# mLSTM in two chunks of 256 tokens instead of four of 128, attention weights transposed by row blocks behind two signals

## The chip, the cores and the metric

The kernel runs on one core of a Trainium2 chip. The metric is the device time of one execution in microseconds (us), as the median of several runs. All data is fp32. Two kinds of matmul occur: on tiles declared `float32r` ("fp32r" below), which the program issues as one matmul instruction each, and on plain fp32 tiles, for which the trace shows two instructions each, called two passes here. The trace writes "f32" for the operands of both kinds.

## The reference

One layer of a hybrid encoder, for 512 prompt tokens and 32 tokens of a running stream (544 columns in all, kept transposed: features on partitions, tokens along the free dimension).

- RMS norm, then one input projection of 2048 features to 8 attention heads (q, k, v), 8 mLSTM heads (q, k, v, output gate) and two gate values for each mLSTM head.
- Attention: for each head two softmax maps over keys of the same or an earlier 64-token group, weights `a = p1 - lambda * p2`, output `a @ v`, norm.
- mLSTM: per head a matrix memory C and a vector n. With gates `ig`, `lf` and `b = cumsum(lf)` inside a chunk, `d[t,s] = exp(b[t] - b[s] + ig[s] - m[t])` for s <= t, the numerator is `w_inter * q C + ((q k^T) * d) v`, the denominator `w_inter * q n + sum_s (q k^T) * d`, and the chunk's end gives the next C, n and the running maximum m. The reference uses chunks of 64; the result is the same for every chunk length up to rounding.
- Output projection, residual, RMS norm, squared-ReLU MLP with 8192 hidden units, residual.

## The kernel before, in words

`build` writes one instruction stream for each engine by hand; semaphores connect them. TensorE is the engine that all others feed.

**Stages.** Stage 1 is the input projection: 57 units (`U_GATES`, then 7 for each head: MK, MQ, K, Q, V, MV, MO). A unit is 16 weight tiles in four quarters, each tile in three fp32r products (high part by high part, high by low, low by high) over two halves of 272 columns: 96 matmuls of 272 columns (L706). Stage 2 is the output projection of the same form, stage 3 the MLP (L955), whose weights are combined by Strassen-like sums. Each quarter of weights is split into high and low by ScalarE (L1069) and VectorE (L1571), in a ring of four.

**The work of a head between units.** While the projection of head h runs, the work on head h-1 is done in 12 pieces (`post(p)` on TensorE, L735, ScalarE, L1147, and VectorE, L1686). On TensorE a piece stands after the second and after the fourth quarter of a unit (`unit`, L711); for the last head the pieces stand between quarters of the output projection (L930 to L933). Between two pieces TensorE so has 48 matmuls of the projection. The pieces that matter here, in their order:

- `transpose_weights` (L770): the four products k q of a 128-token chunk of the mLSTM (L773, to `pp[:, 3]`), the one of the 32 stream tokens (L775), a wait for `weights_ready`, and the ten 128x128 blocks of the attention weights transposed (L781), column block by column block.
- `values` (L785): attention weights by v (L792, L793), and `kw_tok` by `v_aug`, the new part of the state of each chunk (L797) and of the stream (L799).
- `sample_scores` (L802).
- `mlstm` (L812): for each chunk the old state by q (L817) and v by the decayed scores (L818), added in the same PSUM columns; the same for the stream (L820, L821), then the sum of the denominators (L731) that releases `h_done`.
- `sample_transpose`, `sample_values` (L837), `sample_out`, `ms_att`.

Around them ScalarE computes the exponentials of the decay for each chunk (`decay_exps`, L1208) and of the scores (`soft`, L1220); VectorE adds the causal mask to the decay (L1776), forms the attention weights in four row blocks (L1804, L1811; one signal after the last), multiplies k q by the decay (L1818, L1819), splits the transposed weights (L1822, L1824), carries the state from chunk to chunk (L1839, each step waits for the one before through `own`), scales q by the weight of the old state (L1844) and forms the denominators (L1852). The gates of all heads are prepared once in the prologue on 8 partitions: running sums and running maxima in pieces of one chunk (L1645, L1655) and their exponentials (L1143, L1144). `rows_dram` gives each head its rows of M, weight and floor back; only the values in them depend on the chunk length.

Of the kernel before, what the change touches and what calls it, by code (L numbers as in the profile page):

```python
# [15 lines left out]
HEADS, DK, DQK = 8, 128, 64  # L16
# [32 lines left out]
PAD = CONV_W - 1  # L49
UW = T + 2 * PAD  # L50
# [15 lines left out]
SAMPLE_KQ = 256 + P  # L66
# [26 lines left out]
DVE_LINKS = 29  # L93
# [67 lines left out]
def build(nc, xT, wstream, wpairs, smalls, kcT, vc, c0, yT, k_out, v_out, st_out, m_out, conv_out):  # L161
# [3 lines left out]
    with ctx:  # L165
# [108 lines left out]
        with phase_a:  # L274
            def sa(name, shape, dt=f32):
                return phase_a.enter_context(nc.sbuf_tensor(name, shape, dt))
# [31 lines left out]
            decay = sa("decay", [P, T])  # L308
            wi_row, en_row = sa("wi_row", [P, T]), sa("en_row", [P, T])
            squares = (tmp[0], tmp[1], decay, wi_row)  # L310
            state = sa("state", [P, NCH + 1, DK + 1])
# [21 lines left out]
            m_end, nm_end = sa("m_end", [HEADS, 2]), sa("nm_end", [HEADS, NCH + 1])  # L333
# [191 lines left out]
            def _(pool):  # L525
# [54 lines left out]
                def store_head(p):  # L580
                    pool.wait_ge(qk_ready, (p + 1).v)
                    dma_after_waits(k_out[bass.ds(p.v, 1)].rearrange("a p n -> p (a n)"), k_T[:], kv_stored)
                    nc.gpsimd.memset(q_lo[64:128, 0, :].bitcast(f32), 0.0)
                    nc.gpsimd.memset(q_lo[0:64, 1, :].bitcast(f32), 0.0).then_inc(q_lo_cleared, 1)
                    pool.dma_start(v_out[bass.ds(p.v, 1)].rearrange("a p n -> p (a n)"), v_T[:]).then_inc(kv_stored, 16)
                    pool.wait_ge(state_ready, (p + 1).v)
                    dma_after_waits(st_out[bass.ds(p.v, 1)].rearrange("a s p n -> p (a s) n"),
                                    state[:, NCH - 1:NCH + 1, :], st_stored)
# [112 lines left out]
            def _(pe):  # L701
# [33 lines left out]
                def post(p):  # L735
# [324 lines left out]
            def _(act):  # L1060
# [75 lines left out]
                def gates_weights_stage():  # L1136
# [3 lines left out]
                    for c in range(NCH + 1):  # L1140
                        lo, hi = c * P, min(T, (c + 1) * P)
                        prev = 0.0 if c == 0 else (m[0:HEADS, lo - 1:lo] if c < NCH else sm[0:HEADS, S_M0:S_M0 + 1])
                        nc.scalar.activation(wi[0:HEADS, lo:hi], M[0:HEADS, lo:hi], ACT.Exp, scale=-1.0, bias=prev)  # L1143
                        nc.scalar.activation(tmp[1][0:HEADS, lo:hi], g[0:HEADS, lo:hi], ACT.Exp, bias=nm_end[:, c:c + 1])  # L1144
                    nc.scalar.activation(tmp[0][0:HEADS, :], m[0:HEADS, :], ACT.Exp, scale=-1.0).then_inc(gates_exp, 1)

                def post(p):  # L1147
# [57 lines left out]
                    def decay_exps():  # L1205
                        act.wait_ge(decay_sum, (p + 1).v)
                        for c in range(NCH):
                            nc.scalar.activation(decay[:, c * P:(c + 1) * P], decay[:, c * P:(c + 1) * P], ACT.Exp,  # L1208
                                                 scale=-1.0, bias=g_col[:, c, bass.ds(p.v, 1)])
# [346 lines left out]
            def _(dve):  # L1556
# [79 lines left out]
                def gates_scan_stage():  # L1636
# [6 lines left out]
                    for c in range(NCH + 1):  # L1643
                        lo, hi = c * P, min(T, (c + 1) * P)
# [4 lines left out]
                def gates_max_stage():  # L1649
                    z, b, g, M, m = (gates[i][0:HEADS, :] for i in (1, 3, 0, 4, 5))  # L1650
                    link(nc.vector.tensor_tensor(g, g, b, ALU.subtract))
                    for c in range(NCH + 1):
                        lo, hi = c * P, min(T, (c + 1) * P)
                        prev = 0.0 if c == 0 else (m[:, lo - 1:lo] if c < NCH else sm[0:HEADS, S_M0:S_M0 + 1])
# [31 lines left out]
                def post(p):  # L1686
# [86 lines left out]
                    def decay_exponents():  # L1773
                        dve.wait_ge(rows_loaded, ((p + 1) * 48).v)
                        for c in range(NCH):
                            nc.vector.tensor_tensor(decay[:, c * P:(c + 1) * P], decay[:, c * P:(c + 1) * P], causal[:], ALU.add)  # L1776
# [21 lines left out]
                    def s4():  # L1798
# [14 lines left out]
                        last.then_inc(weights_ready, 1)  # L1813

                    def s5():
# [3 lines left out]
                        nc.vector.tensor_tensor(decay[0:DEC, SEQ:T], pp[0:DEC, 2, SAMPLE_KQ - DEC:SAMPLE_KQ], decay[0:DEC, SEQ:T],  # L1819
                                                ALU.mult).then_inc(pt_ready, 1)  # L1820
# [9 lines left out]
                    def s6():  # L1830
# [11 lines left out]
                        nc.vector.scalar_tensor_tensor(out=state[:, NCH, :], in0=c0_sb[:], scalar=wi_row[:, T - 1:T],  # L1842
                                                       in1=pp[:, 2, DK + 1:2 * (DK + 1)], op0=ALU.mult, op1=ALU.add)
                        nc.vector.tensor_tensor(mq_T[:, P:SEQ], mq_T[:, P:SEQ], wi_row[:, P:SEQ], ALU.mult)  # L1844
# [5 lines left out]
                        for c in range(1, NCH):  # L1850
                            s = slice(c * P, (c + 1) * P)
                            last = nc.vector.scalar_tensor_tensor(out=den[:, s], in0=mq_T[:, s], scalar=state[:, c - 1, DK:DK + 1],  # L1852
                                                                  in1=decay[:, s], op0=ALU.mult, op1=ALU.add)
# [550 lines left out]
```

## Time and profile before

| what | value |
|---|---|
| time, median of 3 runs (lowest, highest) | 2382.41 us (2381.94, 2382.99) |
| time of the profiled execution | 2382.16 us |
| its span, first to last instruction | 2380.6 us |
| TensorE busy (share of the span) | 2369.5 us (100%) |
| weight loads busy | 2359.5 us (99%) |
| VectorE busy | 1816.6 us (76%) |
| ScalarE busy | 1111.4 us (47%) |
| GpSimd busy | 300.8 us (13%) |

"Busy" is the time in which at least one instruction of the engine is in flight. A matmul overlaps its successor, so the duration of one (289 ns) is far more than the distance to the next, which the chain of waits shows (48 of them in 6.00 us). In the rows below a line of the chain is: start in us, length in us, engine, tile written, line, count. A line of a timeline is: start, length, engine, line, operation, tiles, shape, count, and in brackets idle time before it. A line of the instruction groups is: line, engine, operation, tiles, shape, count, then busy us, mean ns of one, idle before.

### The profile page before, as it was taken

To read this page: it belongs to the slowest core of one execution; us is meant where nothing else is said; L and a number is where in the kernel's file an instruction comes from. 1 tells how busy PE (TensorE), PEld (TensorE's weight loads), DVE (VectorE), ACT (ScalarE), POOL (GpSimd) and SP (SyncE) were. 2 spreads that over 40 slices of the span, in tenths; PEclk is the share of its full clock that TensorE was granted. 3 is DMA by queue.
4 is the path that set the end of the run, shared out by engine and by line. 5 is a ranking of instruction groups with operands and counts; after the bars stand their busy time and mean duration, and the time that the engine had idled before them with its cause. 6 is when DMAs were issued, how large, how long until landed. Compare 5 with 4: busy or idle time off the path is not lost.

```text
span 2380.6 us, 48572 instructions
## 1 busy us (share of the span) xinstructions
PE 2369.5 (100%) x18882; PEld 2359.5 (99%) x18882; DVE 1816.6 (76%) x2678; ACT 1111.4 (47%) x1764; POOL 300.8 (13%) x397
## 2 busy tenths in 40 slices
PE   8999999999999999999999999999999999999999
PEld 8999999999999999999999999999999999999999
DVE  7477776777767775497878877878988888888887
ACT  5345454554545553364444444444544444444443
POOL 1000000000000100012222122222211110011110
DMA  5324323232332524424434444434856656666654
GB/s 185 114 83 123 106 86 102 84 118 86 110 110 84 170 83 136 136 106 147 155 140 145 142 145 152 155 141 144 294 167 179 173 162 168 172 183 177 176 162 124
DMA packets 116115, 334.77 MB, mean 141 GB/s; under 512 B 13048, under 2 KB 20856, under 8 KB 116000
## 3 DMA queue, kind: packets, MB, share of 16 engines
q1 hardware_dynamic: 88352, 222.14, 28.7%
q0 software_dynamic: 26208, 106.60, 15.4%
q10 hardware_dynamic: 1440, 4.47, 0.5%
q8 instruction: 75, 1.23, 0.2%
q14 instruction: 40, 0.33, 0.0%
HBM read 274.07 MB, written 59.09 MB: 140 GB/s over the span
## 4 chain that ended last, share of the span: by engine, by line
PE 97%; DVE 2%; issue 0%; DMA 0%; ACT 0%; SPq 0%; DVEq 0%; ACTq 0%
PE psum L955 53%; PE psum L706 35%; PE psum L874 1%; PE psum L994 1%; PE psum L731 1%; PE psum L1002 1%; PE psum L998 1%; DVE forms_lo L1978 1%; PE psum L792 1%; PE psum L808 0%; PE psum L746 0%; DVE wp_lo L1964 0%; PE psum L837 0%; PE psum L765 0%; PE psum L763 0%
## 5 line engine op out<-in xcount | busy, mean ns | idle before, releaser
L706 PE MATMUL psum<-act_tiles,w_hi 128*128 128x272 f32 x4544 | 758.4, 289 | 0.0
L955 PE MATMUL psum<-forms_hi,wp_lo 128*128 128x272 f32 x3416 | 711.3, 288 | 0.0
L955 PE MATMUL psum<-forms_hi,wp_hi 128*128 128x272 f32 x3416 | 709.1, 287 | 1.1 <-DVE wp_lo L1964 1.1
L955 PE MATMUL psum<-forms_lo,wp_hi 128*128 128x272 f32 x3416 | 709.8, 287 | 0.0
L706 PEld LDWEIGHTS psum<-act_tiles,w_hi 128*128 128x128 f32 x4544 | 643.0, 188 | 2.8 <-issue 0.2
L955 PEld LDWEIGHTS psum<-forms_lo,wp_hi 128*128 128x128 f32 x3416 | 541.6, 189 | 0.0
L955 PEld LDWEIGHTS psum<-forms_hi,wp_hi 128*128 128x128 f32 x3416 | 537.5, 188 | 1.6 <-DVE wp_lo L1964 1.5
L955 PEld LDWEIGHTS psum<-forms_hi,wp_lo 128*128 128x128 f32 x3416 | 535.3, 188 | 0.0
L706 PE MATMUL psum<-act_tiles,w_lo 128*128 128x272 f32 x2272 | 468.7, 288 | 0.0
L1342 ACT ACTIVATE wp_hi<-ws 128x1024 fp32r<-128x1024 f32 x244 | 259.3, 1063 | 437.9 <-PE psum L955 230.2
L1964 DVE TENSOR_TENSOR wp_lo<-ws,wp_hi 128x1024 fp32r<-128x1024 f32 x244 | 303.9, 1246 | 112.2 <-ACT wp_hi L1342 107.7
L706 PEld LDWEIGHTS psum<-act_tiles,w_lo 128*128 128x128 f32 x2272 | 355.8, 189 | 0.0
L1342 ACT ACTIVATE wp_hi<-wa 128x1024 fp32r<-128x1024 f32 x183 | 194.3, 1062 | 267.1 <-PE psum L955 257.8
L1571 DVE TENSOR_TENSOR w_lo<-w_raw,w_hi 128x512 fp32r<-128x512 f32 x288 | 195.5, 688 | 148.9 <-ACT w_hi L1069 147.6
L1069 ACT ACTIVATE w_hi<-w_raw 128x512 fp32r<-128x512 f32 x288 | 176.5, 627 | 275.8 <-PE psum L706 268.4
L1964 DVE TENSOR_TENSOR wp_lo<-wa,wp_hi 128x1024 fp32r<-128x1024 f32 x183 | 223.3, 1220 | 37.7 <-ACT wp_hi L1342 37.7
L675 POOL DMA_DIRECT2D out_yT<-cbuf x62 | 52.2, 842 | 562.4 <-DVE cbuf L2126 513.7
L643 POOL TENSOR_TENSOR hid<-hid 128x272 f32<-128x272 f32 x32 | 37.1, 1159 | 508.2 <-ACT hid L1440 508.2
L1992 DVE TENSOR_TENSOR ws<-wa 128x1024 f32<-128x1024 f32 x61 | 74.9, 1228 | 1.2 <-DMA wa<-in_wpairs 1.2
L2223 DVE TENSOR_TENSOR forms_lo<-hid,forms_hi 128x544 fp32r<-128x544 f32 (+1 forms) x93 | 75.6, 813 | 0.0
L1998 DVE TENSOR_TENSOR ws<-wa,ws 128x1024 f32<-128x1024 f32 x61 | 74.3, 1218 | 0.2
L2006 DVE TENSOR_TENSOR ws<-ws,wa 128x1024 f32<-128x1024 f32 x61 | 74.3, 1218 | 0.0
(363 smaller groups left out, 2294.0 us busy)
## 6 DMA issues: line engine op xcount, KB each, us to landing
wa<-in_wpairs SPq DMA_DIRECT2D x248, 512.0 KB, 3.7
w_raw<-in_wstream SPq DMA_DIRECT2D x291, 256.0 KB, 2.7
hidden_forms<-hid POOLq DMA_DIRECT2D x32, 952.0 KB, 4.0
hid<-hidden_forms POOLq DMA_DIRECT2D x31, 952.0 KB, 8.7
out_yT<-cbuf POOLq DMA_DIRECT2D x62, 272.0 KB, 6.4
form_raw<-hidden_forms SPq DMA_DIRECT2D x7, 1088.0 KB, 8.4
res<-in_xT POOLq DMA_DIRECT2D x16, 272.0 KB, 3.9
kc_sb<-in_kcT POOLq DMA_DIRECT2D x8, 512.0 KB, 5.3
```

The lines of the kernel that those rows point to most:

```text
L643: nc.gpsimd.tensor_tensor(h[:, 2, :], h[:, 0, :], h[:, 7, :], ALU.subtract).then_inc(term_ready, 1)
L675: pool.dma_start(yT[:, bass.ds((o * 2 + n).v, 1), :].rearrange("p a t -> p (a t)"), cbuf[:, n, :, :].rearrange("p b t -> p (b t)"), accum_ ...
L706: last = nc.tensor.matmul(out[0:m, half, :], w[:, w_slot, col:col + m], x[:, half * HB:(half + 1) * HB], start=start and n_ == 0, stop=sto ...
L955: return nc.tensor.matmul(BANKS[i], weights[:, w, s], form[:, k, :], start=STARTS[i] and k == 0 and n_ == 0, stop=k == HALF - 1 and n_ == ...
L1069: nc.scalar.activation(w_hi[:, slot, :], w_raw[:, slot, :], ACT.Copy).then_inc(hi_ready, 1)
L1342: nc.scalar.activation(wp_hi[:, SLOT[i], :], src, ACT.Copy).then_inc(wp_hi_ready, 1)
L1571: nc.vector.tensor_tensor(w_lo[:, slot, :], w_raw[:, slot, :], w_hi[:, slot, :].bitcast(f32), ALU.subtract).then_inc(lo_ready, 1)
L1964: nc.vector.tensor_tensor(wp_lo[:, SLOT[i], :], src, wp_hi[:, SLOT[i], :].bitcast(f32), ALU.subtract).then_inc(wp_lo_ready, 1)
L1992: nc.vector.tensor_tensor(ws[:, S_1, :], wa[:, A21, :], wa[:, A22, :], ALU.add).then_inc(s1_ready, 1)
L1998: nc.vector.tensor_tensor(ws[:, S_2, :], wa[:, A11, :], ws[:, S_1, :], ALU.add).then_inc(s2_ready, 1)
L2006: nc.vector.tensor_tensor(ws[:, S_2, :], ws[:, S_2, :], wa[:, A12, :], ALU.add).then_inc(s4_ready, 1)
L2223: nc.vector.tensor_tensor(forms_lo[:, lo:lo + f.stop - f.start, s, :], hid[:, b, f, :], forms_hi[:, f, s, :].bitcast(f32), ALU.subtract).t ...
```

## The change

The mLSTM works in `NM = 2` chunks of `MW = 256` tokens. A chunk of 256 has three 128x128 blocks of scores: the first 128 keys against all 256 queries, and the second 128 keys against the second 128 queries. The latter stand in a new tile `decay_2` of 2 x 128 columns.

- Gates (prologue): the loops over chunks run 3 times (256, 256, 32 columns) instead of 5.
- `transpose_weights`: for each chunk one product of 256 and one of 128 columns instead of two of 128; the product of the stream tokens moves behind the states in `values`. The transposes run row block by row block; `weights_ready` is signalled after the third and after the fourth row block, and TensorE waits for the first ahead of row block 0 and for the second ahead of row block 3.
- `values`: the four state products have the same shape; each two are added in one PSUM region.
- `mlstm`: one product of the old state with 256 columns instead of three with 128, two of v by `decay` with 256 columns and two by `decay_2` with 128 instead of four with 128.
- ScalarE, VectorE: masks, exponentials, states, q scaling and denominators follow the new chunks; the state chain is one step instead of three, and `DVE_LINKS`, the number of steps of a head in which VectorE waits for itself, is 27 instead of 29.

```diff
@@ transpose_weights
-                        for c in range(NCH):
-                            nc.tensor.matmul(pp[:, 3, c * P:(c + 1) * P], mk_T[:, c * P:(c + 1) * P],
-                                             mq_T[:, c * P:(c + 1) * P], start=True, stop=True)
-                        nc.tensor.matmul(pp[:, 2, SAMPLE_KQ - P:SAMPLE_KQ], mk_ident[:, CS:CS + P], mq_T[:, CW - P:CW],
-                                         start=True, stop=True)
-                        pe.wait_ge(weights_ready, (p + 1).v)
-                        for j in range(NCH):
-                            for i in range(j, NCH):
+                        for c in range(NM):
+                            first, second = slice(c * MW, c * MW + P), slice(c * MW + P, (c + 1) * MW)
+                            nc.tensor.matmul(pp[:, 3, c * MW:(c + 1) * MW], mk_T[:, first],
+                                             mq_T[:, c * MW:(c + 1) * MW], start=True, stop=True)
+                            nc.tensor.matmul(pp[:, 2, MW + c * P:MW + (c + 1) * P], mk_T[:, second], mq_T[:, second],
+                                             start=True, stop=True)
+                        for i in range(NCH):
+                            if i in (0, NCH - 1):
+                                pe.wait_ge(weights_ready, (p * 2 + (1 + i // (NCH - 1))).v)
+                            for j in range(i + 1):
@@ values
                         for c in range(NCH):
-                            o = c * (DK + 1) if c < 3 else 512
-                            nc.tensor.matmul(pp[:, 1 + o // 512, o % 512:o % 512 + DK + 1], kw_tok[:, c, :], v_aug[:, c, :],
-                                             start=True, stop=True)
+                            o = c // 2 * (DK + 1)
+                            nc.tensor.matmul(pp[:, 1, o:o + DK + 1], kw_tok[:, c, :], v_aug[:, c, :],
+                                             start=c % 2 == 0, stop=c % 2 == 1)
+                        nc.tensor.matmul(pp[:, 3, 0:P], mk_ident[:, CS:CS + P], mq_T[:, CW - P:CW], start=True, stop=True)
@@ mlstm
-                        for c in range(NCH):
-                            o = pp[:, 0, c * P:(c + 1) * P]
+                        for c in range(NM):
+                            whole = slice(c * MW, (c + 1) * MW)
                             if c:
-                                nc.tensor.matmul(o, state[:, c - 1, 0:DK], mq_T[:, c * P:(c + 1) * P], start=True, stop=False)
-                            nc.tensor.matmul(o, v_aug[:, c, 0:DK], decay[:, c * P:(c + 1) * P], start=(c == 0), stop=True)
+                                nc.tensor.matmul(pp[:, 0, whole], state[:, c - 1, 0:DK], mq_T[:, whole], start=True, stop=False)
+                            nc.tensor.matmul(pp[:, 0, whole], v_aug[:, 2 * c, 0:DK], decay[:, whole], start=(c == 0), stop=False)
+                            nc.tensor.matmul(pp[:, 0, c * MW + P:(c + 1) * MW], v_aug[:, 2 * c + 1, 0:DK],
+                                             decay_2[:, c * P:(c + 1) * P], start=False, stop=True)
@@ ScalarE, decay_exps
+                        for c in range(NM):
+                            whole, second = slice(c * MW, (c + 1) * MW), slice(c * P, (c + 1) * P)
+                            nc.scalar.activation(decay[:, whole], decay[:, whole], ACT.Exp,
+                                                 scale=-1.0, bias=g_col[:, 2 * c, bass.ds(p.v, 1)])
+                            nc.scalar.activation(decay_2[:, second], decay_2[:, second], ACT.Exp,
+                                                 scale=-1.0, bias=g_col[:, 2 * c + 1, bass.ds(p.v, 1)])
@@ VectorE, weights and k q times decay
-                        last.then_inc(weights_ready, 1)
+                            if i >= NCH - 2:
+                                last.then_inc(weights_ready, 1)
...
                         nc.vector.tensor_tensor(decay[:, 0:SEQ], pp[:, 3, :], decay[:, 0:SEQ], ALU.mult)
-                        nc.vector.tensor_tensor(decay[0:DEC, SEQ:T], pp[0:DEC, 2, SAMPLE_KQ - DEC:SAMPLE_KQ], decay[0:DEC, SEQ:T],
-                                                ALU.mult).then_inc(pt_ready, 1)
+                        nc.vector.tensor_tensor(decay_2, pp[:, 2, MW:MW + NM * P], decay_2, ALU.mult).then_inc(pt_ready, 1)
@@ VectorE, s6: states, q scaling, denominators
+                        nc.vector.tensor_tensor(decay[0:DEC, SEQ:T], pp[0:DEC, 3, P - DEC:P], decay[0:DEC, SEQ:T], ALU.mult)
                         own(nc.vector.tensor_copy(state[:, 0, :], pp[:, 1, 0:DK + 1]))
-                        for c in range(1, NCH):
-                            src = pp[:, 1, c * (DK + 1):(c + 1) * (DK + 1)] if c < 3 else pp[:, 2, 0:DK + 1]
-                            own(nc.vector.scalar_tensor_tensor(out=state[:, c, :], in0=state[:, c - 1, :],
-                                                               scalar=wi_row[:, (c + 1) * P - 1:(c + 1) * P], in1=src,
-                                                               op0=ALU.mult, op1=ALU.add))
+                        for c in range(1, NM):
+                            nc.vector.scalar_tensor_tensor(out=state[:, c, :], in0=state[:, c - 1, :],
+                                                           scalar=wi_row[:, (c + 1) * MW - 1:(c + 1) * MW],
+                                                           in1=pp[:, 1, c * (DK + 1):(c + 1) * (DK + 1)],
+                                                           op0=ALU.mult, op1=ALU.add)
...
+                        for c in range(1, NM):
+                            s = slice(c * MW, (c + 1) * MW)
+                            own(nc.vector.scalar_tensor_tensor(out=den[:, s], in0=mq_T[:, s], scalar=state[:, c - 1, DK:DK + 1],
+                                                               in1=decay[:, s], op0=ALU.mult, op1=ALU.add))
+                        nc.vector.tensor_tensor(den[:, P:MW], decay[:, P:MW], decay_2[:, 0:P], ALU.add)
+                        for c in range(1, NM):
+                            s = slice(c * MW + P, (c + 1) * MW)
+                            last = nc.vector.tensor_tensor(den[:, s], den[:, s], decay_2[:, c * P:(c + 1) * P], ALU.add)
                         last.then_inc(den_ready, 1)
```

## Rows read from the trace of the kernel before

**Rows 1.** Page: busy time by engine, and the chain that ended last

```profile
PE 2369.5 (100%) x18882; PEld 2359.5 (99%) x18882; DVE 1816.6 (76%) x2678; ACT 1111.4 (47%) x1764; POOL 300.8 (13%) x397
...
PE 97%; DVE 2%; issue 0%; DMA 0%; ACT 0%; SPq 0%; DVEq 0%; ACTq 0%
```

**Rows 2.** Span of the core in us, and granted TensorE clock

```profile
core 0: 2380.6 us, clock 1.000
```

**Rows 3.** Chain in order of time, the work on one head, 223 to 288 us

```profile
223.62 0.44 PE psum L746 x4
...
245.88 0.89 PE psum L773 x8
246.77 0.22 PE psum L775 x2
246.99 1.16 PE psum L781 x10
248.15 6.01 PE psum L706 x48
...
270.53 0.22 PE psum L818 x2
...
272.09 0.22 PE psum L820 x2
...
285.73 1.33 PE psum L837 x9
```

**Rows 4.** Chain in order of time: sum over plain fp32 columns, 1034 us

```profile
1034.04 0.92 PE psum L731 x4
```

**Rows 5.** Groups by line, TensorE: matmuls of 272 and 128 columns

```profile
L731 PE MATMUL psum<-tmp,ones_r x8: 392/392/468, 41.3 to 1034.6; 128*128 128x272 f32 x8
L817 PE MATMUL psum<-mq_T,state x48: 275/275/275, 169.4 to 891.4; 128*128 128x128 f32 x48
L781 PE MATMUL psum<-mk_ident,big x80: 270/272/331, 145.6 to 867.6; 128*128 128x128 f32 x80
```

**Rows 6.** Timeline around the first transpose, 246 to 248 us

```profile
246.04 0.75 DVE L1811 SCALAR_TENSOR_TENSOR big<-big,inv 128x512 f32<-128x512 f32 x1
...
246.50 0.30 PEld L775 LDWEIGHTS psum<-mq_T,mk_ident 128*128 128x128 f32 x2
...
246.84 1.08 PEld L781 LDWEIGHTS psum<-mk_ident,big 128*128 128x128 f32 x10
246.84 1.31 PE L781 MATMUL psum<-mk_ident,big 128*128 128x128 f32 x10
```

**Rows 7.** Groups by line and shape, VectorE and ScalarE, 100 to 930 us

```profile
L1208 ACT ACTIVATE decay<-decay,g_col 128x128 f32<-128x128 f32 x32 | 10.1, 387 | 0.0
L1839 DVE SCALAR_TENSOR_TENSOR state<-state,wi_row,psum 128x129 f32<-128x129 f32 x24 | 8.4, 349 | 0.8
L1220 ACT ACTIVATE big<-psum,neg_max 128x256 f32<-128x256 f32 x16 | 7.5, 466 | 0.0
L1822 DVE TENSOR_TENSOR big_r<-psum,big_r 128x256 fp32r<-128x256 f32 x8 | 3.4, 425 | 3.8 <-ACT big_r L1230 3.8
```

**Rows 8.** Timeline of VectorE, ScalarE and weight loads, 235 to 271 us

```profile
235.00 0.37 ACT L1220 ACTIVATE big<-psum,neg_max 128x128 f32<-128x128 f32 x1 [1.61 <-DVE neg_max L1786]
...
250.10 1.08 DVE L1824 TENSOR_TENSOR big_r<-psum,big_r 128x896 fp32r<-128x896 f32 x1
...
253.88 0.31 PEld L792 LDWEIGHTS psum<-big_r,v_hi 128*128 128x128 f32 x2
...
268.84 0.19 ACT L1244 ACTIVATION_READ_ACCUMULATOR big<-psum,s_max 64x1 f32 x1
...
270.25 0.31 PEld L818 LDWEIGHTS psum<-decay,v_aug 128*128 128x128 f32 x2
```

**Rows 9.** Waits of the weight loads, whole span

```profile
PEld psum L837 <- DVE big_r L1887: 1.6, 7, 0.2
```

**Rows 10.** Chain in order of time, prologue, 42 to 78 us

```profile
42.41 36.07 PE psum L706 x288
```

More of the change, by code:

```diff
@@ L49 @@
 PAD = CONV_W - 1
+MW = 2 * P
+NM = SEQ // MW
 UW = T + 2 * PAD
@@ L92 @@
 GATE_SLOT = 3
-DVE_LINKS = 29
+DVE_LINKS = 27
 A11, A12, A21, A22 = range(4)
@@ L307, in build @@
             v_new = big_r[:, 0, T:T + 2 * P].rearrange("p (a n) -> p a n", a=2)
-            decay = sa("decay", [P, T])
+            decays = sa("decays", [P, T + NM * P])
+            decay = decays[:, 0:T]
+            decay_2 = decays[:, T:T + NM * P]
             wi_row, en_row = sa("wi_row", [P, T]), sa("en_row", [P, T])
             squares = (tmp[0], tmp[1], decay, wi_row)
-            state = sa("state", [P, NCH + 1, DK + 1])
+            state = sa("state", [P, NM + 1, DK + 1])
             c0_sb = sa("c0_sb", [P, DK + 1])
@@ L332, in build @@
             lam_p = kw_tok[:, 0, :].rearrange("p (a d) -> p a d", a=2)
-            m_end, nm_end = sa("m_end", [HEADS, 2]), sa("nm_end", [HEADS, NCH + 1])
+            m_end, nm_end = sa("m_end", [HEADS, 2]), sa("nm_end", [HEADS, NM + 1])
             gates = [flat(big[:, :, :])[0:GR, i * T:(i + 1) * T] for i in range(7)]
@@ L587, in store_head @@
                     dma_after_waits(st_out[bass.ds(p.v, 1)].rearrange("a s p n -> p (a s) n"),
-                                    state[:, NCH - 1:NCH + 1, :], st_stored)
+                                    state[:, NM - 1:NM + 1, :], st_stored)
                 def prologue(h):
@@ L1139, in gates_weights_stage @@
                     g, M, m, wi = gates[0], gates[4], gates[5], gates[6]
-                    for c in range(NCH + 1):
-                        lo, hi = c * P, min(T, (c + 1) * P)
-                        prev = 0.0 if c == 0 else (m[0:HEADS, lo - 1:lo] if c < NCH else sm[0:HEADS, S_M0:S_M0 + 1])
+                    for c in range(NM + 1):
+                        lo, hi = c * MW, min(T, (c + 1) * MW)
+                        prev = 0.0 if c == 0 else (m[0:HEADS, lo - 1:lo] if c < NM else sm[0:HEADS, S_M0:S_M0 + 1])
                         nc.scalar.activation(wi[0:HEADS, lo:hi], M[0:HEADS, lo:hi], ACT.Exp, scale=-1.0, bias=prev)
@@ L1206, in decay_exps @@
                         act.wait_ge(decay_sum, (p + 1).v)
-                        for c in range(NCH):
-                            nc.scalar.activation(decay[:, c * P:(c + 1) * P], decay[:, c * P:(c + 1) * P], ACT.Exp,
-                                                 scale=-1.0, bias=g_col[:, c, bass.ds(p.v, 1)])
+                        for c in range(NM):
[4 more added lines that the diff above has]
+                                                 scale=-1.0, bias=g_col[:, 2 * c + 1, bass.ds(p.v, 1)])
                         nc.scalar.activation(decay[0:DEC, SEQ:T], decay[0:DEC, SEQ:T], ACT.Exp, scale=-1.0,
@@ L1642, in gates_scan_stage @@
                                                         op0=ALU.min, op1=ALU.subtract))
-                    for c in range(NCH + 1):
-                        lo, hi = c * P, min(T, (c + 1) * P)
+                    for c in range(NM + 1):
+                        lo, hi = c * MW, min(T, (c + 1) * MW)
                         last = nc.vector.tensor_tensor_scan(out=b[:, lo:hi], data0=z[:, lo:hi], data1=zero_row[:, lo:hi],
@@ L1651, in gates_max_stage @@
                     link(nc.vector.tensor_tensor(g, g, b, ALU.subtract))
-                    for c in range(NCH + 1):
-                        lo, hi = c * P, min(T, (c + 1) * P)
-                        prev = 0.0 if c == 0 else (m[:, lo - 1:lo] if c < NCH else sm[0:HEADS, S_M0:S_M0 + 1])
+                    for c in range(NM + 1):
+                        lo, hi = c * MW, min(T, (c + 1) * MW)
+                        prev = 0.0 if c == 0 else (m[:, lo - 1:lo] if c < NM else sm[0:HEADS, S_M0:S_M0 + 1])
                         link(nc.vector.tensor_tensor_scan(out=M[:, lo:hi], data0=g[:, lo:hi], data1=g[:, lo:hi],
@@ L1774, in decay_exponents @@
                         dve.wait_ge(rows_loaded, ((p + 1) * 48).v)
-                        for c in range(NCH):
-                            nc.vector.tensor_tensor(decay[:, c * P:(c + 1) * P], decay[:, c * P:(c + 1) * P], causal[:], ALU.add)
+                        for c in range(NM):
+                            first, second = slice(c * MW, c * MW + P), slice(c * MW + P, (c + 1) * MW)
+                            nc.vector.tensor_tensor(decay[:, first], decay[:, first], causal[:], ALU.add)
+                            nc.vector.tensor_tensor(decay_2[:, c * P:(c + 1) * P], decay[:, second], causal[:], ALU.add)
                         nc.vector.tensor_tensor(decay[:, SEQ:T], decay[:, SEQ:T], causal[:, 0:DEC], ALU.add).then_inc(decay_sum, 1)
@@ L1835, in s6 @@
                             dve.wait_ge(st_stored, (p * 16).v)
+                        nc.vector.tensor_tensor(decay[0:DEC, SEQ:T], pp[0:DEC, 3, P - DEC:P], decay[0:DEC, SEQ:T], ALU.mult)
                         own(nc.vector.tensor_copy(state[:, 0, :], pp[:, 1, 0:DK + 1]))
-                        for c in range(1, NCH):
-                            src = pp[:, 1, c * (DK + 1):(c + 1) * (DK + 1)] if c < 3 else pp[:, 2, 0:DK + 1]
-                            own(nc.vector.scalar_tensor_tensor(out=state[:, c, :], in0=state[:, c - 1, :],
-                                                               scalar=wi_row[:, (c + 1) * P - 1:(c + 1) * P], in1=src,
-                                                               op0=ALU.mult, op1=ALU.add))
-                        nc.vector.scalar_tensor_tensor(out=state[:, NCH, :], in0=c0_sb[:], scalar=wi_row[:, T - 1:T],
+                        for c in range(1, NM):
[3 more added lines that the diff above has]
+                                                           op0=ALU.mult, op1=ALU.add)
+                        nc.vector.scalar_tensor_tensor(out=state[:, NM, :], in0=c0_sb[:], scalar=wi_row[:, T - 1:T],
                                                        in1=pp[:, 2, DK + 1:2 * (DK + 1)], op0=ALU.mult, op1=ALU.add)
-                        nc.vector.tensor_tensor(mq_T[:, P:SEQ], mq_T[:, P:SEQ], wi_row[:, P:SEQ], ALU.mult)
+                        nc.vector.tensor_tensor(mq_T[:, MW:SEQ], mq_T[:, MW:SEQ], wi_row[:, MW:SEQ], ALU.mult)
                         nc.vector.tensor_tensor(mq_T[:, CS:CW], mq_T[:, CS:CW], wi_row[:, SEQ:T], ALU.mult).then_inc(state_ready, 1)
@@ L1849, in s6 @@
                         nc.vector.tensor_copy(den[:, 0:P], decay[:, 0:P])
[L1850 to L1853, printed above, removed]
+                        for c in range(1, NM):
[6 more added lines that the diff above has]
+                            last = nc.vector.tensor_tensor(den[:, s], den[:, s], decay_2[:, c * P:(c + 1) * P], ALU.add)
                         last.then_inc(den_ready, 1)
```

1 line of the change is left out of this document (removed).

## The prediction

> **What bounds the kernel now.** I read the page first: TensorE and its weight loads are busy all the time, VectorE 76%, and the chain that ended last is 97% TensorE [rows 1], at a granted clock of 1.000, the upper of its levels, 2.4 GHz [rows 2]. So I then read the chain in order of time over one head [rows 3]. The reader is to see that it never leaves TensorE there except in front of L837: 48 products of the projection take 6.01 us, and each piece adds its own length to the span. It follows that an instruction of TensorE is paid in full, and one of VectorE or ScalarE only if TensorE comes to wait for it. The waits of the weight loads name one such place in the heads, L837 behind L1887 [rows 9]; the timeline shows a second, at the first transpose (below).
>
> **Price of a pass.** A plain fp32 product is two passes. With 128 columns, 14 passes fill 270.53 to 272.09 [rows 3], so 0.111 us each. With 256 columns the trace has no plain fp32 pass. Bounds: 0.111 below (a wider pass is no cheaper than a narrower one) and 0.230 above, from L731 with 272 plain fp32 columns, four in 0.92 us [rows 4]. The instruction durations say the same: 392 ns against 275 ns [rows 5], 117 ns for 144 more columns. I take the line between the two, 0.111 + 128 x (0.119 / 144) = 0.217 us, as 272 is by far the nearer width. A pass thus costs about its columns, and a product made twice as wide saves nearly nothing per column.
>
> The columns themselves don't stay the same: a chunk of 256 has the block of the first keys against the later queries in addition, where the old form had the state.
>
> **TensorE, per head.**
> - k q: before 4 products of 128, 8 passes, 0.89 us [rows 3]. After: 4 passes of 256 and 4 of 128, 4 x 0.217 + 4 x 0.111 = 1.31. That is +0.42.
> - Stream product (L775, 0.22 [rows 3]): moved behind the states, same shape, 0. It leaves the place between k q and the transposes.
> - States (L797, L799): same products, same shapes, 0.
> - `mlstm`: before 14 passes of 128, 1.56. After: 2 passes of 256 for the state, 4 of 256 and 4 of 128 for v, 6 x 0.217 + 4 x 0.111 = 1.75. That is +0.19.
> - Transposes: ten before and after, in another order. Four transposes take 0.44 [rows 3], so ten take 1.10, but L781 takes 1.16, and its first matmul lasts 331 ns where the median is 272 [rows 5]. The timeline tells why: the last row block of L1811 ends at 246.79, the first load for L781 starts at 246.84, 0.34 after that for L775, where two passes are 0.22 apart, and together with its matmul instead of 0.11 ahead [rows 6]. It waited, and the matmul lost 0.06 us. After the change k q lasts 1.31 instead of 1.11 with the stream product, so the load is due some 0.2 later than the 246.72 at which it was due before, at 246.92. The third row block is ready near 246.1 (L1811 starts the fourth at 246.04) and the fourth at 246.79, so both signals come early. The stall goes: -0.06. The longer k q alone would hide it; the second signal adds nothing. What is late next is nothing in this piece.
>
> Sum: 0.42 + 0.19 - 0.06 = +0.55 us a head, over 8 heads +4.4 us (the last head's pieces stand in the output projection, with the same cost).
>
> **What lies beside it, at nothing.**
> - VectorE, k q by decay: the 32x32 operation of L1819 goes to a later stage, and one of 256 columns like L1822 (0.43 [rows 7]) comes: at most +0.43 before the split weights are ready. They are ready at 250.10 + 1.08 = 251.18, and the load for L792 is due at 253.88 [rows 8]: 2.7 us of cover. If it were gone, TensorE would pay the 0.43.
> - VectorE, states and denominators: two of three chained steps (349 ns each [rows 7]) and their waits go, q scaling loses 128 of 384 columns, the denominators take one wide and two narrow operations for three narrow ones, the moved L1819 comes in. Net about -0.4 us. The next need for its results is two units later, so that gains nothing.
> - ScalarE, decay: two of four exponentials get 128 more columns, 387 ns to about 490 (L1220 takes 370 ns for 128 and 466 for 256 columns [rows 7, 8]): +0.2. Behind them ScalarE sits idle 1.61 us until the maxima come [rows 8]. With that cover gone the probabilities would come later and with them `weights_ready`, up to 0.2.
> - `mlstm` starts with its exponentials ready at 269.03 and its load at 270.25 [rows 8], 1.2 us. Both follow TensorE's own signals, so they move together.
> - The wait at L837, 0.23 us in seven heads [rows 9], ends a chain that starts at `h_done`, behind everything that changes. It stays.
> - Prologue: fewer scans and exponentials on VectorE and ScalarE. The chain there is 288 projection products in 36.07 us [rows 10], 0.125 each, as in the heads: no wait to remove.
> - Stores, loads and the queues of SP and GpSimd: same number, same size. The new waits: for the second signal nothing on TensorE's queue but the last four transposes stands behind it, and ScalarE and VectorE wait for those.
>
> **A rule of the skill.** The trace shows a weight load for every pass, and loads of 128 columns start 0.11 apart in the plain passes [rows 6]. The Trainium skill, in TensorE: Matmul & The Clock Gate, section LDWEIGHTS, puts such a load at columns / 1.2 GHz, 107 ns. By that rule the narrow pass could be bound by its load, not by its columns, and fewer, wider passes would then be the cheaper form. By the section on the issue gap (columns / 2.4 GHz plus 2.5 ns), the wide pass would cost 109 ns, and the sum would be an estimated -4.2 us. The 272-column row of this trace stands against it: 0.230, where that formula gives 116 ns.
>
> **The rivals.**
> - *Wide passes are cheap.* If the load sets the narrow pass, and a wide one costs only what fp32r passes of such width do (0.125 at 272 columns, L706 [rows 3]; 0.118 scaled to 256), then k q is +0.03 and `mlstm` 6 x 0.118 + 0.44 - 1.56 = -0.41. With the stall -0.44 a head, -3.5 us: 2378.9. The sections cited above say the like. Against it: both rows of L731. For it: 109 ns between 128-column passes is near the load's spacing. 0.05.
> - *The first transpose keeps its loss and the second wait adds one* (the other side). Place: L781. If the 0.06 is the price of a signalled wait in front of a load, whenever the signal came, it stays, and ahead of row block 3 comes a second one. Then +0.61 + 0.06 = 0.67 a head, +5.4 us: 2387.8. It decides from 0.60 us a head on (4.8 us), so it is enough that the loss merely stays. A wide pass that costs the full 0.230 comes out the same: 10 x 0.013 more a head, +1.0, also 2387.8. For it: the loss is the same size in every head. Against: the load followed the end of L1811 by 0.05 us, as a wait would. 0.33.
> - *The relief of VectorE pays.* It would need TensorE to wait for the states or denominators. The rows show no such wait. It would take back at most the 0.4 a head, on the sum 2386.8 - 3.2 = 2383.6. 0.03.
>
> **How the numbers follow.** The profiled execution took 2382.16 with its span of 2380.6; the median is 2382.41, 0.25 above. All terms are differences on the chain, so I add them to the median: 2382.41 + 4.4 = 2386.8, +0.18%. A measurement of this kernel can tell about 0.2%, 4.8 us, from no change: the forecast is a small loss, just inside that bound. My own case holds 0.59. Its error is some 0.5 us (0.002 us on each of the 80 wide passes, and 0.5 us of spread between the runs shown), so 0.05 of it lies beyond the bound and counts as slower with the second rival: 0.38. Within 0.2%: 0.54 of my case and the third rival's 0.03, 0.57. Faster: the first rival, 0.05. Low end: stall 0.07, wide pass 0.215, and a run 0.6 below, 2385.6. High end: wide pass at 0.230 and the stall kept, +6.3, 2388.7. Range 2385.6 to 2388.7. Only the first rival and part of the third lie outside.
>
> **What would show it.** Right: k q near 1.31 us and `mlstm` near 1.75 without the stream, passes of 256 columns 0.217 apart, ten transposes in 1.10 with the first load 0.11 ahead of its matmul, VectorE some 3 us less busy, units of 48 still 6.01. Wrong: wide passes near 0.12, or a wait in front of L792, L818 or the last four transposes, or a changed wait at L837.

## The result and the profile after

The changed kernel takes 2386.62 us (median of 21 runs), the kernel before 2382.34 us beside it (21 runs): ratio 1.0017, 95% interval 1.0011 to 1.0023, a loss of 4.3 us. One of the changed kernel's runs took 5424.09 us at the same granted clock of 1.000; nothing here explains it, and without it the median would be 2386.57. The profiled execution took 2386.75 us, its span is 2385.2 us. A second comparison on another occasion gave 2386.28 against 2382.22 us, +4.1 us. The forecast was +4.4 us.

The page of the changed kernel, busy time by engine and the chain that ended last, to be held against [rows 1]:

```profile
PE 2374.2 (100%) x18850; PEld 2362.1 (99%) x18850; DVE 1813.1 (76%) x2662; ACT 1112.4 (47%) x1760; POOL 300.6 (13%) x397
...
PE 98%; DVE 1%; ACT 0%; issue 0%; DMA 0%; DVEq 0%; ACTq 0%
```

TensorE issues 32 matmuls fewer and is busy 4.7 us longer; VectorE is busy 3.5 us less, which is worth nothing. The chain in order of time over the same head shows where the time is paid (each row: start, length, engine, tile, line, count; before: [rows 3]):

```profile
246.05 0.43 PE psum L777 x2
246.48 0.22 PE psum L779 x2
246.70 0.43 PE psum L777 x2
247.13 0.22 PE psum L779 x2
247.35 1.09 PE psum L786 x10
248.45 6.01 PE psum L709 x48
...
257.37 0.23 PE psum L805 x2
...
271.05 0.43 PE psum L824 x2
271.48 0.22 PE psum L825 x2
271.70 0.43 PE psum L823 x2
272.13 0.43 PE psum L824 x2
272.56 0.22 PE psum L825 x2
```

L777 and L779 are k q, L786 the transposes, L805 the stream product in its new place, L823 to L825 the prompt's part of `mlstm`. For them x2 is one product in two passes; a transpose is one. k q takes 1.30 us where L773 took 0.89; `mlstm` 1.73 where 14 passes took 1.56; ten transposes 1.09 where L781 took 1.16; a unit of 48 products still 6.01. The duration of the wide pass, grouped by line, fits between the rows of 128 and 272 columns [rows 5], and the spread of the transposes has lost its 331 ns:

```profile
L777 PE MATMUL psum<-mq_T,mk_ident x32: 378/379/382, 144.1 to 869.6; 128*128 128x256 f32 x32
L786 PE MATMUL psum<-mk_ident,big x80: 270/272/274, 145.4 to 871.1; 128*128 128x128 f32 x80
```

The timeline at the first transpose (before: [rows 6]): the load starts 0.11 ahead of its matmul, and VectorE's four row blocks end at 245.01 + 1.94 = 246.95, ahead of the load at 247.08. The room is small, 0.13 us, and a signal needs 0.05 of it (last section).

```profile
245.01 1.94 DVE L1824 SCALAR_TENSOR_TENSOR big<-big,inv 128x128 f32<-128x128 f32 x4
...
247.08 1.13 PEld L786 LDWEIGHTS psum<-mk_ident,big 128*128 128x128 f32 x10
247.19 1.26 PE L786 MATMUL psum<-mk_ident,big 128*128 128x128 f32 x10
```

The covers that the prediction counted on are there as well. In the timeline of the changed kernel, the split weights (L1837) are ready at 251.59 and the load for L797 is due at 254.17; ScalarE still idles 1.39 us behind the decay (1.61 before [rows 8]); the stream's exponentials are ready at 269.54, `mlstm`'s first load starts at 270.76.

```profile
235.17 0.37 ACT L1231 ACTIVATE big<-psum,neg_max 128x128 f32<-128x128 f32 x1 [1.39 <-DVE neg_max L1799]
250.51 1.08 DVE L1837 TENSOR_TENSOR big_r<-psum,big_r 128x896 fp32r<-128x896 f32 x1
...
254.17 0.31 PEld L797 LDWEIGHTS psum<-big_r,v_hi 128*128 128x128 f32 x2
...
269.35 0.19 ACT L1255 ACTIVATION_READ_ACCUMULATOR big<-psum,s_max 64x1 f32 x1
...
270.76 0.31 PEld L824 LDWEIGHTS psum<-decays,v_aug 128*128 128x128 f32 x2
```

In the waits of the weight loads (what waited, for what, us in total, times, longest), the one known wait in the heads is as it was, 1.7 us in seven heads where it was 1.6 [rows 9]:

```profile
PEld psum L845 <- DVE big_r L1905: 1.7, 7, 0.2
```

**A ruler for small differences.** Most effects here are below what the medians can tell: with 11 runs of a kernel the 95% interval of a ratio is some 0.0009 to either side, 2 us. The chain is finer. In each trace I take the distance from the first to the last of the eight `values` pieces (its nine products of the attention weights), seven heads of work. The rows of the two kernels, before and then after:

```profile
152.94 1.57 PE psum L792 x9
873.90 1.57 PE psum L792 x9
```

```profile
152.70 1.57 PE psum L797 x9
877.34 1.57 PE psum L797 x9
```

That is 720.96 and 724.64 us: +3.68, or 0.526 us a head; over eight heads 4.2 us. The second profiled execution of the changed kernel gave 724.63, so the ruler itself repeats well within 0.1 us. The same distance of every run (each ratio is against the kernel before on the same chip, whose median lay between 2382.15 and 2382.34 us):

| kernel | seven heads, us | a head against before | median, us | ratio (95% interval) |
|---|---|---|---|---|
| before | 720.96 | | 2382.34 | |
| changed | 724.64 | +0.53 | 2386.62 | 1.0017 (1.0011 to 1.0023) |
| changed, again | 724.63 | +0.52 | 2386.28 | 1.0017 (1.0008 to 1.0026) |
| changed, one signal | 724.63 | +0.52 | 2385.84 | 1.0015 (1.0006 to 1.0024) |
| changed, one signal, again | 724.66 | +0.53 | 2386.39 | 1.0016 (1.0007 to 1.0025) |
| changed, narrow passes | 725.19 | +0.60 | 2386.77 | 1.0019 (1.0010 to 1.0028) |
| before, wide k q | 723.47 | +0.36 | 2384.82 | 1.0011 (1.0002 to 1.0020) |
| before, stream product moved | 722.61 | +0.24 | 2383.85 | 1.0007 (0.9998 to 1.0016) |
| before, two signals | 720.51 | -0.06 | 2381.90 | 0.9999 (0.9990 to 1.0008) |
| before, stream products of 32 columns | 721.00 | +0.01 | 2382.25 | 1.0000 (0.9991 to 1.0009) |
| before, early split | 719.01 | -0.28 | 2380.44 | 0.9992 (0.9983 to 1.0001) |
| before, two signals and early split | 718.50 | -0.35 | 2379.79 | 0.9990 (0.9981 to 0.9999) |

### The profile page after: what moved, and what is told of

The parts are those of the page before. It is cut to its first block, busy times and chain, and to the rows that moved or that the text cites. A ratio compares the mean times of both kernels' runs of the same rounds, so it can differ in the third digit from the quotient of the medians.

```text
span 2385.2 us, 48488 instructions
## 1 busy us (share of the span) xinstructions
PE 2374.2 (100%) x18850; PEld 2362.1 (99%) x18850; DVE 1813.1 (76%) x2662; ACT 1112.4 (47%) x1760; POOL 300.6 (13%) x397
## 4 chain that ended last, share of the span: by engine, by line
PE 98%; DVE 1%; ACT 0%; issue 0%; DMA 0%; DVEq 0%; ACTq 0%
PE psum L963 53%; PE psum L709 35%; PE psum L1040 1%; PE psum L882 1%; PE psum L1002 1%; PE psum L734 1%; PE psum L1010 1%; PE psum L1006 1%; PE psum L797 1%; PE psum L814 0%; PE psum L749 0%; PE psum L845 0%; PE psum L768 0%; PE psum L766 0%; PE psum L786 0%; PE psum L802 0%
## 5 line engine op out<-in xcount | busy, mean ns | idle before, releaser
L2010 DVE TENSOR_TENSOR ws<-wa 128x1024 f32<-128x1024 f32 x61 | 75.0, 1229 | 1.6 <-DMA wa<-in_wpairs 1.6
L2020 DVE TENSOR_TENSOR ws<-wa 128x1024 f32<-128x1024 f32 x61 | 74.3, 1219 | 0.0
```

The lines of the kernel that those rows point to most:

```text
L2010: nc.vector.tensor_tensor(ws[:, S_1, :], wa[:, A21, :], wa[:, A22, :], ALU.add).then_inc(s1_ready, 1)
L2020: nc.vector.tensor_tensor(ws[:, S_3, :], wa[:, A11, :], wa[:, A21, :], ALU.add).then_inc(s3_ready, 1)
```

## The experiments

The theory: a plain fp32 pass costs its columns, so the change pays for 256 more pass columns in `mlstm` and 512 in k q; the 0.06 us at the first transpose is a wait, and whatever stands ahead of the transposes covers it. The rivals: the weight load sets the pass; the 0.06 us is a fixed price.

**Wide k q alone**, in the kernel before:

```diff
                         for c in range(NCH):
-                            nc.tensor.matmul(pp[:, 3, c * P:(c + 1) * P], mk_T[:, c * P:(c + 1) * P],
-                                             mq_T[:, c * P:(c + 1) * P], start=True, stop=True)
+                            w = P if c % 2 else 2 * P
+                            nc.tensor.matmul(pp[:, 3, c * P:c * P + w], mk_T[:, c * P:(c + 1) * P],
+                                             mq_T[:, c * P:c * P + w], start=True, stop=True)
```

> The kernel before, with the k q products of the changed kernel (two of 256, two of 128 columns, all into the same bank), nothing else. Theory (a pass costs its columns): k q 1.31 instead of 0.89 us, +0.42, the stall of 0.06 hidden by it, +0.36 a head, +2.9 us, 2385.2, ratio 1.0012. Rival (the load sets the narrow pass, wide ones are cheap): k q 0.92, the stall halved, about 0, 2382.3.

2384.82 us, +2.5 against 2382.29 beside it, and +0.36 us a head in the trace, as expected. Its chain:

```profile
245.93 1.31 PE psum L774 x8
247.24 0.22 PE psum L776 x2
247.46 1.10 PE psum L782 x10
```

Eight passes before and after, and 0.42 us more: the number of passes and loads did not change, only the columns did. This is the larger half of the change's loss, made without anything else of it.

**The changed kernel in narrow passes**, the same columns in twice the passes:

```diff
-                            nc.tensor.matmul(pp[:, 3, c * MW:(c + 1) * MW], mk_T[:, first],
-                                             mq_T[:, c * MW:(c + 1) * MW], start=True, stop=True)
+                            for n in (first, second):
+                                nc.tensor.matmul(pp[:, 3, n], mk_T[:, first], mq_T[:, n], start=True, stop=True)
...
-                            if c:
-                                nc.tensor.matmul(pp[:, 0, whole], state[:, c - 1, 0:DK], mq_T[:, whole], start=True, stop=False)
-                            nc.tensor.matmul(pp[:, 0, whole], v_aug[:, 2 * c, 0:DK], decay[:, whole], start=(c == 0), stop=False)
+                            for k in range(2):
+                                n = slice(c * MW + k * P, c * MW + (k + 1) * P)
+                                if c:
+                                    nc.tensor.matmul(pp[:, 0, n], state[:, c - 1, 0:DK], mq_T[:, n], start=True, stop=False)
+                                nc.tensor.matmul(pp[:, 0, n], v_aug[:, 2 * c, 0:DK], decay[:, n], start=(c == 0), stop=(k == 0))
```

> The changed kernel, with each product of 256 columns written as two of 128 (five products, 20 narrow passes for 10 wide ones a head); same output columns. Theory (a pass costs its columns and some 3 to 5 ns): +0.05 us a head, +0.4 us, 2387.0. Rival (each pass pays for its load, wide passes save it): 10 more loads of 0.1 us a head, +1 us a head, 2394.

2386.77 us, and 725.19 against 724.64 us in the trace: 0.08 us a head for 10 more passes, 8 ns each (0.05 had been expected). Four narrow passes (0.44) take what two wide ones do (0.43) to 0.02 us:

```profile
246.34 0.44 PE psum L778 x4
```

So wide passes save almost nothing per column, and the rival that they are cheap is gone from both sides.

**Stream products over 32 columns**, in the kernel before: what is the floor of a pass?

```diff
-                        nc.tensor.matmul(pp[:, 2, SAMPLE_KQ - P:SAMPLE_KQ], mk_ident[:, CS:CS + P], mq_T[:, CW - P:CW],
+                        nc.tensor.matmul(pp[:, 2, SAMPLE_KQ - DEC:SAMPLE_KQ], mk_ident[:, CS:CS + P], mq_T[:, CW - DEC:CW],
...
-                        o = pp[:, 1, 0:P]
-                        nc.tensor.matmul(o, c0_sb[:, 0:DK], mq_T[:, CW - P:CW], start=True, stop=False)
-                        nc.tensor.matmul(o, v_aug[:, NCH, 0:DK], decay[:, T - P:T], start=False, stop=True)
+                        o = pp[:, 1, P - DEC:P]
+                        nc.tensor.matmul(o, c0_sb[:, 0:DK], mq_T[:, CW - DEC:CW], start=True, stop=False)
+                        nc.tensor.matmul(o, v_aug[:, NCH, 0:DK], decay[:, T - DEC:T], start=False, stop=True)
```

> The kernel before, with the three products of the stream tokens over the 32 columns that are used instead of 128 (six passes a head). Columns alone: 0.03 instead of 0.11 us a pass, -0.08 x 6 = -0.5 us a head, less 0.16 lost to the wait at the transposes, -0.32 a head, -2.6 us, 2379.8. Floor (a pass is never shorter than its load of 128 columns, some 0.11 us, as the two passes of 32 columns at L846 with the 0.09 us that the unit after them takes longer suggest): no change, 2382.3 within 0.4. I expect the floor.

2382.25 against 2382.15 us, and 721.00 against 720.96 us in the trace: no change for a quarter of the columns. The chain and the weight loads of this run say why:

```profile
246.87 0.14 PE psum L775 x2
247.02 1.24 PE psum L781 x10
...
272.20 0.14 PE psum L820 x2
272.34 0.22 PE psum L821 x2
272.57 0.33 PE psum L731 x2
```

```profile
271.93 0.30 PEld L820 LDWEIGHTS psum<-mq_T,c_sb 128*128 128x128 f32 x2
272.15 0.30 PEld L821 LDWEIGHTS psum<-decay,v_aug 128*128 128x128 f32 x2
272.37 0.30 PEld L731 LDWEIGHTS psum<-big_r,ones_r 128*128 128x128 f32 x2
```

L820 ends 0.08 us sooner (0.14 for 0.22) and the sum behind it takes 0.08 longer (0.33 for 0.25 or 0.26 elsewhere). The loads come in pairs 0.22 apart, 0.11 each, as if nothing had changed. So a pass takes the longer of two times: 0.11 us, however few its columns are, and what its columns take; at 128 columns both are nearly equal. That the 0.11 is the time of the load is a reading, since the edit changed the columns and not the load. The transposes of `sample_transpose` speak for it, here in the run with the early split, where no wait follows them (L831 has 64 moving columns and loads 128 columns of weights, L832 loads 32):

```profile
277.83 0.64 PE psum L831 x8
278.47 0.06 PE psum L832
278.52 6.21 PE psum L707 x48
```

The unit behind them is 0.20 longer than the usual 6.01, so the nine take 0.64 + 0.06 + 0.20 = 0.90 us: about eight times 0.11, and next to nothing for the one whose load is narrow. The rival's premise was true as far as this goes; what it missed is that the columns beyond 128 cost in full.

**Two signals and row order alone**, in the kernel before (the edit of the transposes and of `weights_ready` as in the diff of the change):

> The kernel before, with the row order and the two signals alone. Theory (the 0.06 us at the first transpose is a wait for the fourth row block): it goes, ten transposes 1.10 instead of 1.16 us, 8 x 0.06 = 0.5 us faster, 2381.9, ratio 0.9998. Rival (it is the fixed price of a signalled wait in front of a load): 1.16 stays, a second one comes, +0.5 us, 2382.9.

In the trace -0.45 us over seven heads, 0.06 a head, as expected; the median, 2381.90 against 2382.29, is by itself inside the noise. The transposes take 1.09, and the load starts 0.11 ahead of its matmul:

```profile
246.54 1.13 PEld L782 LDWEIGHTS psum<-mk_ident,big 128*128 128x128 f32 x10
246.65 1.26 PE L782 MATMUL psum<-mk_ident,big 128*128 128x128 f32 x10
```

It was a wait, and a second signalled wait in the middle costs nothing that the trace shows.

**One signal in the changed kernel** (old column order, one signal after the fourth block):

> The changed kernel, but with the old column order of the transposes and one signal after the fourth row block. Theory (the longer k q hides the wait, the second signal adds nothing): time of the changed kernel, 2386.6 within 0.3; ten transposes still 1.09 to 1.10 us, the first load about 0.11 ahead of its matmul. Rival (the two signals removed the stall): the stall of 0.06 us a head is back, +0.5 us, 2387.1, and the load starts together with its matmul.

The heads are the same to 0.01 us (724.63, 724.64), the transposes 1.09:

```profile
247.44 1.09 PE psum L785 x10
```

So in the changed kernel the second signal does nothing. The median, though, came out at 2385.84, 0.8 below that of the changed kernel and outside what I had expected. As the heads were equal, I ran both once more side by side:

> The changed kernel once more, beside its one-signal form on the same chip. Theory (the head pieces are the same to 0.01 us in both, and what the first comparison showed between them, 2386.6 against 2385.8, lies in the MLP and differs from program to program or chip to chip without a cause in this change): 2386.3 within 0.5, within 0.4 of the one-signal form. Rival (row order and the second signal cost 0.1 us a head): again 0.7 above the one-signal form, with the seven heads longer in its chain.

> The one-signal form once more. Theory: within 0.4 of the changed kernel run beside it, heads equal to 0.02 us. Rival: 0.7 below it.

2386.28 and 2386.39 us, ratios 1.0017 (1.0008 to 1.0026) and 1.0016 (1.0007 to 1.0025), and the heads again agree (724.63 and 724.66). The 0.8 us did not come back. What made it is not shown. In the profiled executions of the first pair the distance from the sum of norm 2 to the end of the span was 1347.3 and 1346.7 us, in work that the edit does not touch; in the second pair it was 1346.3 in both, so the changed kernel alone differs there by 1.0 us between two executions.

**The stream product moved alone**, in the kernel before, one signal:

```diff
-                        nc.tensor.matmul(pp[:, 2, SAMPLE_KQ - P:SAMPLE_KQ], mk_ident[:, CS:CS + P], mq_T[:, CW - P:CW],
-                                         start=True, stop=True)
...
+                        nc.tensor.matmul(pp[:, 3, 0:P], mk_ident[:, CS:CS + P], mq_T[:, CW - P:CW], start=True, stop=True)
                         nc.tensor.matmul(pp[:, 2, DK + 1:2 * (DK + 1)], kw_tok[:, NCH, :], v_aug[:, NCH, :],
                                          start=True, stop=True).then_inc(pv_done, 1)
...
-                        nc.vector.tensor_tensor(decay[:, 0:SEQ], pp[:, 3, :], decay[:, 0:SEQ], ALU.mult)
-                        nc.vector.tensor_tensor(decay[0:DEC, SEQ:T], pp[0:DEC, 2, SAMPLE_KQ - DEC:SAMPLE_KQ], decay[0:DEC, SEQ:T],
-                                                ALU.mult).then_inc(pt_ready, 1)
+                        nc.vector.tensor_tensor(decay[:, 0:SEQ], pp[:, 3, :], decay[:, 0:SEQ], ALU.mult).then_inc(pt_ready, 1)
...
+                        nc.vector.tensor_tensor(decay[0:DEC, SEQ:T], pp[0:DEC, 3, P - DEC:P], decay[0:DEC, SEQ:T], ALU.mult)
                         own(nc.vector.tensor_copy(state[:, 0, :], pp[:, 1, 0:DK + 1]))
```

> The kernel before, with the product of the stream tokens moved behind the states, one signal. Theory (a wait, covered by what stands ahead of it): the load for the first transpose becomes due 0.22 us earlier, at a signal that stays where it is, so ten transposes take 1.16 + 0.22 = 1.38 and the product costs 0.22 in its new place: +0.22 a head, +1.8 us, 2384.1, ratio 1.0007. Rival (fixed price): 1.16 stays and the move costs nothing, 2382.3.

+0.24 us a head, 2383.85 us, where +0.22 and 2384.1 had been expected. The wait now stands openly in the waits of the weight loads and in the chain, which leaves TensorE there:

```profile
PEld psum L779 <- DVE big L1810: 2.1, 8, 0.3
```

```profile
244.36 1.10 DVE big L1810 x3
245.46 0.10 issue
245.56 0.75 DVE big L1810
246.31 0.04 issue
246.36 1.31 PE psum L779 x10
```

The wait is 0.26 us in each of the eight heads (2.1 in all). In the changed kernel the same move is free because the longer k q took the product's place as cover: there the load comes 0.13 us behind the block.

**The wait at L837.** It is not part of the change, but the trace names it in both kernels. VectorE copies V out of PSUM and splits a quarter of weights before it splits the stream's transposed weights, for which TensorE waits. The edit, in the loop over units on VectorE, runs that stage (`s9`) right behind the unit before:

```diff
+                    split_weights = stages[S9_AT]
+                    stages[S9_AT] = None
                     for n_ in range(PER_HEAD):
                         unit(h * PER_HEAD + (U_HEAD + n_), pieces=stages[2 * n_:2 * n_ + 2])
+                        if 2 * (n_ + 1) == S9_AT:
+                            split_weights()
```

(`S9_AT` is 10.)

> The kernel before, with VectorE's split of the stream's transposed weights (L1885, L1887) ahead of the evacuation of V instead of one quarter behind it, in the seven heads that run beside the projection. Theory (a wait that ends VectorE's queue order): L1887 ends near 284.6 instead of 285.67 of the head shown, L837 takes 1.06 instead of 1.33 us, -0.27 x 7 = -1.9 us, 2380.4, ratio 0.9992. Rival (the chain through ScalarE sets it): no change.

2380.44 against 2382.15 us, and -1.95 us over seven heads, 0.28 a head, as expected. The nine products take 1.06 where they took 1.33, and the split ends at 283.46, one us ahead of the load at 284.45:

```profile
284.73 1.06 PE psum L838 x9
```

```profile
283.25 0.21 DVE L1888 TENSOR_TENSOR big_r<-psum,big_r 128x64 fp32r<-128x64 f32 x1
...
284.45 0.90 PEld L838 LDWEIGHTS psum<-cache_r,big_r 128*128 128x128 f32 x7
```

**Both together**, four chunks of 128, two signals, early split:

> The kernel before, with four chunks of 128, the row order with two signals and the early split of the stream's weights. Theory: both gains add, -0.5 - 1.9 = -2.4 us, 2379.9, ratio 0.9990: faster than both kernels. Rival (the places share one slack of VectorE): only the larger of the two.

2379.79 us against 2382.15: ratio 0.9990 (0.9981 to 0.9999), a little faster than both kernels; seven heads 718.50 us, -2.46. The gains add: -0.45 - 1.95 = -2.40. The rival of one shared slack, by which only the larger would come, is out.

```profile
247.15 1.09 PE psum L783 x10
...
285.81 1.06 PE psum L839 x9
```

## Why the prediction was right

- *The bound.* TensorE is paid in full, and the rest is free: VectorE lost 3.5 us of work, and the heads grew by what TensorE's pieces grew: 0.41 + 0.17 - 0.07 = 0.51 us from the rows, 0.526 by the ruler. Right.
- *The price of the wide pass.* Taken between 128 and 272 columns at 0.217 us; 0.215 to 0.217 measured (two in 0.43). The narrow passes and the wide k q show that it is the columns that cost. Right. That the price lies on a line was an assumption; 256 lies near the measured 272.
- *k q.* +0.42 a head forecast, +0.41 in the changed kernel, +0.42 alone. Right.
- *`mlstm`.* +0.19 forecast, 1.73 - 1.56 = +0.17 measured. Right to 0.02.
- *Stream product and states.* Nothing forecast. The product takes 0.22 to 0.23 in its new place. Right for the changed kernel; alone the move costs 0.24, since it takes cover away from the transposes.
- *Transposes.* -0.06 forecast, 1.16 to 1.09, -0.07 measured. The reason given, a wait for the fourth row block that the longer k q hides, holds: one signal gives the same heads. The room was forecast at 0.13 us (load due at 246.92, block ready at 246.79) and is 0.13 us (247.08, 246.95).
- *Sum.* 0.55 a head forecast, 0.526 in the trace, because k q, `mlstm` and the transposes were each 0.01 to 0.02 better. Over eight heads 4.4 against 4.2 us; the medians say 4.3 and 4.1.
- *The range.* Its ends don't follow from their terms. The low end, stall 0.07, wide pass 0.215 and a run 0.6 below, adds up to 2386.0, not 2385.6. The high end, wide pass 0.230 and the stall kept, adds up to +5.9, 2388.3; +6.3 comes out only with the second rival's second wait on top. Both medians, 2386.62 and 2386.28, lie between the tighter ends too.
- *The first rival* (wide passes are cheap) fell. Passes of 32 columns stayed 0.11 us apart, and passes of 256 took 0.216. The Trainium skill, TensorE: Matmul & The Clock Gate, section LDWEIGHTS, puts a load of 128 columns at 107 ns; the trace agrees. The same page of the Trainium skill, section on the back-to-back issue gap, gives columns / 2.4 GHz plus 2.5 ns, by which a pass of 256 columns would take an estimated 109 ns; for plain fp32 operands the trace does not agree.
- *The second rival* (a fixed price at the first transpose) fell by the two signals alone. *The third* (the relief of VectorE pays) fell by the trace of the changed kernel: no wait ended there, so none could be saved.

## What to carry to other kernels

When one engine's chain fills the span, cost a change by that engine's instructions alone, and count columns, not instructions, down to 128 of them: here a longer chunk removed serial steps on VectorE, which were free, and added score columns on TensorE, which were not. Before a product is moved, ask what waits behind it: an instruction ahead of a wait may be its only cover. And read the list of waits of the bound engine first: the one that came back in seven of the eight heads (1.6 us in all; the heads gained 1.95 without it) was worth more than the stall at the transposes (0.5 us), and went away by an exchange of two steps in VectorE's queue.

## What the runs showed of the hardware

- A pass of a plain fp32 product with a stationary tile of 128x128 takes 0.111 us at 32 columns (by what its successor loses) and at 128, 0.216 at 256 and 0.230 at 272. Below 128 columns nothing is saved: the loads stay 0.11 us apart. The chain's 0.14 us for two passes of 32 columns is misleading, since the next instructions pay the rest. A transpose of a plain fp32 tile is one instruction, not two: ten blocks are x10 and take 1.09 us.
- A signal from VectorE to a weight load takes 0.05 us, in the kernel before at the first transpose [rows 6] and again in the run with the moved product (fourth block ready at 246.31, load at 246.36). At L837 it is 0.06: L1887 ends at 285.67, the load starts at 285.73. A wait whose signal came earlier costs nothing that the trace shows.
- The work in the MLP, the same in all these kernels, took 1346.3 to 1347.3 us in the profiled executions; the changed kernel alone gave both ends. What is smaller than that has to be read inside the part that was edited.
